# Another gate stage in a hybrid decoder step: unrolled, with wide one-hot operations and the upper weights on GpSimd

## The edit

The gate stage is no longer a loop. The transposes still follow 52 up tiles, and the gate stage now begins right there: 64 up tiles carry the 112 quads, the first of them none, at even distances of 4.5 steps; 12 plain tiles follow. A quad's one-hot matrices are built by two VectorE operations over all four tokens instead of twelve over one each. GpSimd, not ScalarE, makes the upper weights up to the first down tile; VectorE makes the lower ones as before.

```diff
-LOOP1 = 56
-LOOP2 = NGB // 2
-TAIL = NK - LOOP1 - 4 * LOOP2
+LOOP1 = 52
+TAIL = 12
+GATED = NK - LOOP1 - TAIL
+def quads_of(t):
+    lead = KT
+    first = [lead + (2 * q + 1) * (KT * GATED - lead) // (2 * BQ * NGB) for q in range(BQ * NGB)]
+    return [(p % KT, q) for q, p in enumerate(first) if p // KT == t]
+def blocks_after(t):
+    return [q // BQ for k, q in quads_of(t - 1) if q % BQ == BQ - 1] if t else []
...
-    hot = [at(f"hot{i}", [P, QT, NK], F32R, s3 + 4096 * i) for i in range(RING)]
+    hot = [at(f"hot{i}", [P, 2, QT, NK], F32R, s3 + 4096 * i) for i in range(RING)]
...
 # GpSimd
+            for n in range(SHARED, N_D + 1):
+                pool.wait_ge(raw_in[n % 4], n // 4 * 16 + 16)
+                pool.wait_ge(tile_done, n - 1)
+                pool.sem_inc(passed, 1)
+                nc.gpsimd.tensor_scalar(w_hi[n % 2][:, :, :], w_raw[n % 4][:, :, :], 1.0, 1.0, ALU.mult, ALU.mult
+                                        ).then_inc(w_hi_done, 1)
...
 # TensorE
-            stage(N_U, LOOP1 - 4, hn2)
+            stage(N_U, LOOP1, hn2)
...
-            stage(N_U + LOOP1 - 4, 4, hn2)
-            pe.wait_ge(bank_read, DCH)
-            first = N_U + LOOP1
-            with pe.Fori(0, LOOP2) as i:
-                for j in range(4):
...
-                        if k in (2, 6):
-                            q = 2 * j + k // 4
-                            gate_quad(q % RING, i * 2 * BQ + q)
+            for t in range(GATED):
+                n = N_U + LOOP1 + t
+                def quads(k):
+                    for at_, q in quads_of(t):
+                        if at_ == k:
+                            if q == 0:
+                                pe.wait_ge(bank_read, DCH)
+                            gate_quad(q)
+                pe.wait_ge(pair_free[n % 2], n // 2 + 1)
+                product(n, n, n_hi, n_lo, n % 2, quads)
             stage(N_D - TAIL, TAIL, hn2)
...
 # ScalarE
-                    A(w_hi[(j + 1) % 2][:, :, :], w_raw[(j + 1) % 4][:, :, :], ACT.Copy).then_inc(w_hi_done, 1)
...
+            for t in range(GATED):
+                for b in blocks_after(t):
+                    store_gates(b)
+                for _, q in quads_of(t):
+                    gates_out(q)
+                up_tile(LOOP1 + t)
...
 # VectorE
-                for t in range(QT):
-                    at_ = [chT[:, s, ds(n * QT + t, 1)] for s in range(2)]
-                    V.tensor_scalar(hot[q][:, t, :], iot[:, :], at_[1], None, ALU.is_equal)
-                    for s in range(2):
-                        last = V.tensor_scalar(hotg[q][:, t, s, :], iot[:, :], at_[0],
-                                               f(g_hl[:, s, ds(n * QT + t, 1)]), ALU.is_equal, ALU.mult)
-                last.then_inc(hotg_done, 1)
+                V.tensor_tensor(hot[q][:, :, :, :],
+                                iot[:, :].unsqueeze(1).unsqueeze(1).to_broadcast([P, 2, QT, NK]),
+                                chT[:, 0:2, n * QT:(n + 1) * QT].unsqueeze(3).to_broadcast([P, 2, QT, NK]),
+                                ALU.is_equal).then_inc(hot_done, 1)
+                dve.wait_ge(hot_done, n + 1)
+                V.tensor_tensor(hotg[q][:, :, :, :],
+                                f(hot[q][:, 0, :, :]).unsqueeze(2).to_broadcast([P, QT, 2, NK]),
+                                f(g_hl[:, :, n * QT:(n + 1) * QT]).rearrange("p s t -> p t s").unsqueeze(3
+                                ).to_broadcast([P, QT, 2, NK]), ALU.mult).then_inc(hotg_done, 1)
...
+            for t in range(GATED):
+                n = N_U + LOOP1 + t + 1
+                weights_lo(n, n)
+                for _, q in quads_of(t):
+                    add_low(q)
+                    if q + RING < BQ * NGB:
+                        find(q + RING)
```

More of the change, by code:

```diff
@@ L63 @@
     0, 4, 8, 16, 24, 32, 40, 56, 64, 72, 80, 96, 224, 352)
-LOOP1 = 56
-LOOP2 = NGB // 2
-TAIL = NK - LOOP1 - 4 * LOOP2
-assert NGB == 2 * LOOP2 and TAIL == 16 and LOOP1 % 4 == 0
+LOOP1 = 52
+TAIL = 12
+GATED = NK - LOOP1 - TAIL
+assert LOOP1 % 4 == 0 and TAIL % 4 == 0
+def quads_of(t):
[4 more added lines that the diff above has]
+    return [q // BQ for k, q in quads_of(t - 1) if q % BQ == BQ - 1] if t else []
 SHARED = N_U + LOOP1 + 1
@@ L287, in quad_views @@
     def quad_views(q):
-        place_ = gst[q // BQ][:, :, QT * (q % BQ):QT * (q % BQ + 1)]
+        place_ = gst[q // BQ % 2][:, :, QT * (q % BQ):QT * (q % BQ + 1)]
         pair_ = ps[:, 4 + 2 * (q % 2):6 + 2 * (q % 2), :].rearrange("p b (u s e) -> p (b u) s e", s=2, e=NK)
@@ L344, in build @@
     a_stored = [sem(f"a_stored{i}") for i in range(4)]
-    gparts_done, hotg_done, g_mm, g_hi_out = (
-        sem(n) for n in ("gparts_done", "hotg_done", "g_mm", "g_hi_out"))
+    gparts_done, hot_done, hotg_done, g_mm, g_hi_out = (
+        sem(n) for n in ("gparts_done", "hot_done", "hotg_done", "g_mm", "g_hi_out"))
     g_stored = [sem(f"g_stored{i}") for i in range(2)]
     c_in = [sem(f"c_in{i}") for i in range(2)]
+    cg_set = sem("cg_set")
     c_raw, c_hi_done, c_lo_done = sem("c_raw"), sem("c_hi_done"), sem("c_lo_done")
@@ L719, in _, with gate_quad @@
                 last.then_inc(ct_done, 1)
-            def gate_quad(q, n):
+            def gate_quad(n):
+                q = n % RING
                 pe.wait_ge(hotg_done, n + 1)
@@ L727, in gate_quad @@
                     last = nc.tensor.matmul(ps[:, 4 + 2 * (q % 2) + t // 2, (t % 2) * 2 * P:(t % 2 + 1) * 2 * P],
-                                            hot[q][:, t, :], hotg[q][:, t, :, :].rearrange("p s e -> p (s e)"),
+                                            hot[q][:, 1, t, :], hotg[q][:, t, :, :].rearrange("p s e -> p (s e)"),
                                             start=True, stop=True)
                 last.then_inc(g_mm, 1)
-            stage(N_U + LOOP1 - 4, 4, hn2)
-            pe.wait_ge(bank_read, DCH)
-            first = N_U + LOOP1
-            with pe.Fori(0, LOOP2) as i:
-                for j in range(4):
-                    pe.wait_ge(pair_free[j % 2], i * 2 + (first // 2 + j // 2 + 1))
-                    def quads(k):
-                        if k in (2, 6):
-                            q = 2 * j + k // 4
-                            gate_quad(q % RING, i * 2 * BQ + q)
-                    product(j, i * 4 + (first + j), n_hi, n_lo, j % 2, quads)
+            for t in range(GATED):
[8 more added lines that the diff above has]
+                product(n, n, n_hi, n_lo, n % 2, quads)
             stage(N_D - TAIL, TAIL, hn2)
@@ L1021, in _, with up_tiles @@
             act.wait_ge(sc_copied, 3 * PH + 1)
-            def up_tiles(i0, i1, before=None, after=None):
+            def up_tiles(i0, i1):
                 with act.Fori(i0, i1) as i:
                     for j in range(4):
-                        if before:
-                            before(j, i - i0)
                         act.wait_ge(tile_done, i * 4 + (N_U + j + 1))
@@ L1034, in up_tiles @@
                                       ).then_inc(a_stored[j], 16)
-                        if after:
-                            after(j, i - i0)
-            up_tiles(0, LOOP1 // 4 - 2)
+            up_tiles(0, LOOP1 // 4 - 1)
             act.wait_ge(picked, 1)
             A(chosen[:, :, 2, :], chosen[:, :, 2, :], ACT.Exp).then_inc(gate_exp, 1)
-            up_tiles(LOOP1 // 4 - 2, LOOP1 // 4 - 1)
+            up_tiles(LOOP1 // 4 - 1, LOOP1 // 4)
             for c in range(DCH):
@@ L1050, in _ @@
             A(g_hl[:, 0, :], chT[:, 2, :], ACT.Copy).then_inc(gparts_done, 1)
-            def weights_hi(base):
-                def of(j, i):
-                    act.wait_ge(raw_in[(j + 1) % 4], i * 16 + ((base + j + 1) // 4 * 16 + 16))
-                    A(w_hi[(j + 1) % 2][:, :, :], w_raw[(j + 1) % 4][:, :, :], ACT.Copy).then_inc(w_hi_done, 1)
[L1057 to L1081, removed]
@@ L1083, in _, with up_tile, gates_out @@
-            up_tiles(LOOP1 // 4 - 1, LOOP1 // 4)
+            def up_tile(e):
+                n = N_U + e
+                act.wait_ge(tile_done, n + 1)
+                act.wait_ge(a_stored[e % 4], e // 4 * 16 + 16)
+                A(halves(ast[e % 4][:, :]), opair(n % 2), ACT.Gelu).then_inc(pair_free[n % 2], 1)
+                act.wait_ge(pair_free[n % 2], n // 2 + 2)
+                act.dma_start(a_dram[e, :, :], ast[e % 4][:, :]).then_inc(a_stored[e % 4], 16)
+            def gates_out(q):
+                if q % BQ == 0:
+                    act.wait_ge(g_stored[q // BQ % 2], q // BQ // 2 * 16 + 16)
+                act.wait_ge(g_mm, q + 1)
+                gates_, quad = quad_views(q)
+                A(gates_, quad[:, :, 0, :].rearrange("p t e -> p e t"), ACT.Copy).then_inc(g_hi_out, 1)
@@ L1084, in _, with store_gates @@
+            def store_gates(b):
+                act.wait_ge(bank_read, DCH + BQ * (b + 1))
+                A(c_gate[0][:, b, :, :], gst[b % 2][:, 0:E1G, :], ACT.Copy).then_inc(cg_set, 1)
```

(44 more changed lines are left out.)

## The program it belongs to

```python
def peer(h, wq, k1, k2, u, v):
    ...
        v1, i1 = lax.top_k(s1, PEER_TOPK)
        v2, i2 = lax.top_k(s2, PEER_TOPK)
        cand = (v1[..., :, None] + v2[..., None, :]).reshape(PEER_BLOCK, PEER_HEADS, PEER_TOPK * PEER_TOPK)
        ...
        sv, pos = lax.top_k(cand, PEER_TOPK)
        idx = jnp.take_along_axis(cidx, pos, axis=-1)
        gate = jax.nn.softmax(sv, axis=-1)
        act = jax.nn.gelu(jnp.einsum('nd,nhkd->nhk', hb.astype(F32), u[idx].astype(F32)), approximate=False)
        return jnp.einsum('nhk,nhkd->nd', (gate * act).astype(hb.dtype), v[idx])
```

## The kernel as it stood

| | before |
|---|---|
| median of 3 runs | 2373.05 us (2372.02 to 2375.8) |
| profiled execution | 2374.29 us, span 2372.5 us |
| PE, PEld busy | 2289.4 us (96%), 2205.7 us (93%) |
| DVE busy | 1718.5 us (72%) |
| ACT, POOL busy | 678.0 us (29%), 903.5 us (38%) |
| granted TensorE clock | 0.992 |
| chain that ended last | PE 71%, DVE 20%, issue 5% |

### Its profile

How to read it: one execution, slowest core, us unless ns; L and a number is a source line. 1 busy time by engine, 2 the same in 40 slices (tenths; PEclk the granted TensorE clock), 3 DMA queues, 4 the chain that set the end, 5 groups by cost and what they waited for, 6 DMA issues and landing times.

```text
span 2372.5 us, 42420 instructions
## 1 busy us (share of the span) xinstructions
PE 2289.4 (96%) x15340; PEld 2205.7 (93%) x15340; DVE 1718.5 (72%) x3717; ACT 678.0 (29%) x931; POOL 903.5 (38%) x566
## 2 busy tenths in 40 slices
PE   7999999999999999999999999999999999999997
PEld 6899999998999999999999999999999999999996
DVE  7337322998675299999589999997137777777775
ACT  3212210773020011111133333334233333333332
POOL 3442423454554466666500000000035665555520
PEclk9999999999999999999999999999999999999998
DMA  4343456457554456663355454454389999999972
GB/s 161 111 125 107 150 170 209 155 155 244 177 184 137 133 187 213 208 197 133 128 182 163 167 172 167 160 180 164 133 272 341 322 334 327 328 328 328 341 242 75
DMA packets 318719, 475.30 MB, mean 200 GB/s; under 512 B 18464, under 2 KB 229024, under 8 KB 314800
## 3 DMA queue, kind: packets, MB, share of 16 engines
q1 hardware_dynamic: 185536, 256.47, 34.3%
q10 hardware_dynamic: 110576, 150.56, 18.4%
q0 software_dynamic: 22528, 67.19, 7.9%
HBM read 392.75 MB, written 148.52 MB: 228 GB/s over the span
## 4 chain that ended last, share of the span: by engine, by line
PE 71%; DVE 20%; issue 5%; ACT 1%; DMA 1%; DVEq 1%; POOL 0%; ACTq 0%; POOLq 0%
PE ps L468 40%; PE ps L756 26%; DVE hotg L1614 6%; DVE hot L1612 3%; DVE w_lo L1621 1%; DVE gst L1628 1%; PE ps L686 1%; DVE ii L1396 1%; DVE xpad L1353 1%; PE ps L617 1%; DMA sr<-sig_scratch 1%; PE ps L609 1%; PE ps L727 1%; PE ps L564 1%; DVE rstd L1415 0%
## 5 line engine op out<-in xcount | busy, mean ns | idle before, releaser
L468 PE MATMUL ps<-n_hi,w_hi 128*128 128x288 f32 x2048 | 442.6, 297 | 28.5 <-DVE w_lo L1621 24.8
L468 PE MATMUL ps<-n_hi,w_lo 128*128 128x288 f32 x2048 | 436.9, 294 | 0.0
L468 PE MATMUL ps<-n_lo,w_hi 128*128 128x288 f32 x2048 | 435.9, 294 | 0.0
L415 POOL TENSOR_SCALAR w_hi<-w_raw 128x1024 fp32r<-128x1024 f32 x153 | 189.6, 1239 | 582.2 <-issue 433.4
L418 POOL TENSOR_TENSOR w_lo<-w_raw,w_hi 128x1024 fp32r<-128x1024 f32 x153 | 402.6, 2631 | 12.8
L432 POOL DMA_INDIRECT ag<-act_scratch,aidx x128 | 146.5, 1144 | 593.2 <-DMA act_scratch<-ast 554.5
L756 PE MATMUL ps<-c_hi,w_lo 128*128 128x448 f32 x1024 | 371.5, 363 | 0.0
L756 PE MATMUL ps<-c_lo,w_hi 128*128 128x448 f32 x1024 | 371.2, 362 | 0.0
L756 PE MATMUL ps<-c_hi,w_hi 128*128 128x448 f32 x1024 | 369.1, 360 | 0.8 <-issue 0.8
L468 PEld LDWEIGHTS ps<-n_hi,w_hi 128*128 128x128 f32 x2048 | 325.5, 188 | 42.3 <-DVE w_lo L1621 37.1
L468 PEld LDWEIGHTS ps<-n_lo,w_hi 128*128 128x128 f32 x2048 | 328.1, 188 | 0.0
(11 more groups left out here) (261 smaller groups left out, 3584.5 us busy)
## 6 DMA issues: line engine op xcount, KB each, us to landing
v_rows<-in_down SPq DMA_DIRECT2D x128, 512.0 KB, 5.1
w_raw<-in_up SPq DMA_DIRECT2D x128, 512.0 KB, 3.9
w_raw<-in_down SPq DMA_DIRECT2D x128, 512.0 KB, 6.6
w_raw<-in_trunk SPq DMA_DIRECT2D x96, 512.0 KB, 3.6
act_scratch<-ast ACTq DMA_DIRECT2D x128, 288.0 KB, 4.1
c_act<-act_scratch ACTq DMA_DIRECT2D x16, 1792.0 KB, 11.7
gate_scratch<-gst ACTq DMA_DIRECT2D x28, 1024.0 KB, 3.9
c_gate<-gate_scratch ACTq DMA_DIRECT2D x15, 1792.0 KB, 25.9
```

Source lines behind the costliest of these rows:

```text
L415: nc.gpsimd.tensor_scalar(w_hi[j % 2][:, :, :], w_raw[j][:, :, :], 1.0, 1.0, ALU.mult, ALU.mult).then_inc(w_hi_done, 1)
L468: last = nc.tensor.matmul(ps[:, 2 * p + a, 0:w], wt[:, k, :], act[:, k, t0 + a * w:t0 + (a + 1) * w], start=k == 0 and part == 0, stop=k = ...
```

## Timing with the edit

The kernel now needs 1.2% less time.

The changed kernel took 2344.84 us (median), against 2372.8 us before: a ratio of 0.9877, 95% interval 0.9858 to 0.9897. One of its four runs took 5547.23 us and counts in this median; the ratio rests on the other three, from 2343.08 to 2345.42 us. The profiled execution took 2344.26 us, its span is 2342.5 us.

A forecast was written before the change was run, and what follows sets the result against it. The prediction took VectorE to bound the gated tiles at 8.0 us, and TensorE after the change at 7.2 us. A gain of 40 us less a wait of 8 us gave some 30 us less: 2345 us, range 2333 to 2363 us.

The forecast's parts named there:

- What bounded the stage: Gated tiles before the change: VectorE sets the end with 8.0 us a tile, TensorE needs 7.3 us.
- VectorE's new price: Gated tiles after the change: VectorE needs 6.9 us at 1.75 quads a tile, including 0.3 us for GpSimd's interference.
- What the new limit brings: Last 76 up tiles: TensorE becomes the limit at 7.2 us a gated tile, 575 us fall to 535 us.
- What is given back: Start of the gate stage: with four covering tiles gone, TensorE waits once for about 8 us.
- The terms of the wait: After the transposes: four one-hot builds of 2.5 us each and a lower part, with one tile to hide behind.
- The last sum: Whole kernel: 40 - 8, or some 30 us less, all on the path to the end; 2345 us predicted.
- Which part carries the gain: Gated tiles: wide one-hot operations and 1.75 quads a tile together bring VectorE from 8.0 to 6.9 us.
- GpSimd instead of ScalarE: Gated tiles before the change: the upper weights on ScalarE are off VectorE's path; no gain of their own was given.
- The way to be slower: Gated tiles: GpSimd always slows VectorE, 1.45 us a wide operation, 8.3 us a tile, about 2410 us; chance of slower 0.08.

## Looking back

### Why the prediction was right, and where its terms were off

The prediction was 2345 us, and the time was 2344.84 us. The main cause of the gain is that VectorE's work for a gated tile fell from 8.0 to 6.9 us, below TensorE's 7.2 us, so that TensorE runs the gate stage without a gap.

- **What bounded the stage.** The prediction said VectorE, with 8.0 us a tile against 7.3 us for TensorE. Right: between 1200 and 1600 us of the span VectorE was busy 400.00 us before and 384.18 us after, TensorE 377.13 us before and 400.00 us after.
- **VectorE's new price.** It forecast 6.9 us for a tile with 1.75 quads, 0.3 us of it for GpSimd's interference. 384.18 of 400 us, with 7.17 us a tile, are 6.89 us. The interference is the difference to the same kernel with ScalarE making the upper weights, where VectorE is busy 362.55 us: 384.18 - 362.55 = 21.6 us in 400 us, or 0.39 us a tile, near the estimate.
- **What the new limit brings.** It forecast 40 us less for the last 76 up tiles. They ended 28.9 us earlier; with the wait at the start and its slow matmuls added back, 8.0 and 2.1 us, that is 39.0 us.
- **What is given back.** This step was mis-sized: the prediction allowed one wait of about 8 us while VectorE builds the one-hot matrices of the first four quads. The wait is 8.0 us, but after it TensorE runs at its lower clock for a while: the first 12 matmuls took 3.22 us instead of 12 x 0.132 = 1.58, the next quad 0.85 instead of 0.47, the 24 behind it 0.13 us too long. That makes 2.1 us, and the start costs 10.1 us, not 8. (In the kernel before, 12 matmuls behind a short wait at the full clock took 1.86 us, so 0.28 us of the 2.1 are not the clock's.) With one lower part made ahead of the first four quads' matrices and one between them the kernel took 2336.02 us, so the wait was on the path.
- **The terms of the wait.** The 8 us don't come out of the terms that the prediction named: four finds of 2.5 us and a lower part of 1.14 us, less one tile of 6.35 us, are 4.8 us. It left out the 2.8 us from the start of that tile to the first find, in which the chosen experts and their gates are copied out of PSUM. With ScalarE making the upper weights the wait was 7.1 us, so some 0.9 us of the 8.0 come with GpSimd's copy. That the size was right is partly luck.
- **The last sum.** 40 - 8 us off 2373 us gives 2341 us; the forecast of 2345 us lies 4 us above that without a term for it. The start cost 2.1 us more than forecast and the last 76 tiles without it gained 1 us less, which brings the measured time near 2345 us. The agreement to 0.2 us is luck.
- **Which part carries the gain.** The prediction put wide operations and fewer quads a tile into one sum and didn't ask what each is worth alone. With ScalarE making the upper weights, wide operations at two quads a tile took 2343.99 us, and narrow operations at 1.75 quads 2347.97 us. The first brings VectorE below TensorE (378.23 and 400.00 us busy of 400), the second level with it (398.70 and 397.72 us), so either alone gives nearly the whole gain. Both are needed only because GpSimd makes the upper weights: beside GpSimd the same two kernels took 2359.73 and 2378.18 us.
- **GpSimd instead of ScalarE.** The prediction held that the upper weights on ScalarE were off the path. Right: putting them back there gave 2343.39 us, the same time. This part of the change gains nothing; it costs 16 to 30 us where VectorE has no room, and is hidden where it has.
- **The way to be slower.** The prediction's rival, about 2410 us, had GpSimd slow every wide operation to 1.45 us. It slows only those that it meets, by up to 0.84 us (2.06 instead of 1.22), and the mean of the two operations rose to 1.41 and 1.30 us, with 1.23 and 1.22 us beside an idle GpSimd. The rival's price was also summed wrongly: with 1.45 us for each wide operation a quad is 0.60 + 2 x 1.45 + 0.2 = 3.7 us, not 3.9, a tile 1.45 + 1.75 x 3.7 = 7.9 us, and the kernel some 2390 us.

What unrolling the loop and starting the stage four tiles earlier are worth alone wasn't tried. In the unrolled kernel with narrow operations a tile with two quads still takes VectorE 8.01 us, so unrolling took nothing off the work that set the pace.

### What to carry to other kernels

Where two engines take turns to limit a stage, work out for each the time of one period. The gain ends where the second takes over, and two improvements that each reach that point aren't worth the sum of their gains. Before moving work off an idle engine, ask whom its new owner disturbs: here the copy cost no time on ScalarE and took 0.39 us a tile from VectorE on GpSimd. At the start of a pipelined stage, make what the next tile needs before filling the buffers that run ahead.
